# Grouping TensorE's rounds by shape in an eight-core two-block transformer kernel

## The chip, the cores and the metric
One Trainium2 chip, all 8 cores. Each core computes 64 of the 512 tokens and reads every weight for itself; the cores do not talk to each other. The metric is the device time in microseconds of the slowest core.

## The reference
Everything is fp32. Width 1024, 512 tokens, two blocks in a row.

The first block: `h = rms_norm(x)`, one projection to q, k, v (512 wide each, 8 heads of 64) and u (512 wide). q and k are normalised per head. Each token attends to a window of 8 rows x 16 columns of an 8 x 64 grid, with a bias per relative place. u goes through a multi-scale pool (means over 2, 4, 8 and 16 tokens) and a small product per group. Both together go through `w_out` (called out1), the residual is added, then `rms_norm` (norm2) and the gated feed-forward `(silu(h2 @ w_gate) * (h2 @ w_up)) @ w_down` (ffn1 and down1, 2816 wide).

The second block: `xn = rms_norm(h)`, one projection to q, k, v, three conv inputs cb, cc, cx and two gates. Attention is over a sliding window of 128 tokens with a sink per head, 8 query heads and 2 key heads. The conv branch is `cb * causal_conv(cc * cx)` with three taps. `merged = sigmoid(ga) * (attn @ w_attn) + sigmoid(gc) * (conv @ w_conv)`, then an output product (out2) and the residual. The second feed-forward is `up = causal_conv(hn @ w_up)` with three taps, `h + (silu(gate) * val) @ w_down`, and a last `rms_norm`.

## The kernel before
**Tokens.** A core owns 64 tokens (OWN). In the first block it also computes the 130 tokens before them (the halo), so its window WIN is 194 columns. In the second block, q and the conv branch need only 2 or 4 tokens ahead of its own (AHEAD).

**First block.** Weights are stationary, tokens stream. Each fp32 weight is split by hand: ScalarE copies it to a rounded high part w_hi (L1106), and the low part w_lo = w - w_hi is a subtraction on VectorE (L1427, the first 9 blocks of 128 columns) or GpSimd (L532, the other 7 blocks), unless the panel is in BY_VECTOR, when VectorE does both parts. A step is one matmul with w_hi (L607) and one with w_lo (L608). Weights come as panels of 16 blocks of 128 x 128, 1 MB each, 103 panels (numbers 0 to 102). Panels 8 to 11 are out1, 12 to 33 ffn1 (one panel for each of 22 tiles, gate and up), 34 to 44 down1. Three split panels fit in w_hi and w_lo. A panel is prepared, three panels ahead, where the code calls `prepare` for the last tile that uses the one before it in the same place: out1 tiles 1, 3, 5 and 7 call it for panels 11, 12, 13 and 14.

**First attention.** 16 units u, half a head each. The loop runs over u in 0 to 18: the score product of unit u (L766, 64 rows of contraction, 384 columns, in PSUM bank 4 + u % 2), three or four steps of the value and u projections (BESIDE), at three places the products with the values (L789), and the transposes of the probabilities of unit u - 3 (L775). VectorE adds the bias and takes the maximum (L1549), ScalarE the exponential (L1230), VectorE scales (L1559).

**From out1 to ffn1.** VectorE makes x1 (L1602, L1604), ScalarE and VectorE make the high and low part of its normalised chunks h1s (L1083, L1453). ffn1's tile 0 waits for each chunk; it takes chunks 0 to 5 of gate and of up, then chunks 6 and 7. Behind tile 0 TensorE makes the statistic of norm2; ScalarE takes the root (L1139), VectorE the reciprocal (L1422), and the takes of the tiles stand behind it. A tile fills two of four PSUM banks, so tile 2 waits until tile 0 is taken.

**Second block.** Here tokens are stationary and weights stream, 512 columns a matmul, in plain fp32 (each matmul is two passes and shows as two records). A round is what one panel is used for: an own round has four matmuls with the 64 own tokens (tile of 128 x 64, two side by side in the array, L863), a halo round four matmuls with 32 columns of tokens that begin with the tokens ahead (128 x 32, four side by side, L867). Quad 0 and quad 1 are 8 panels each (46 to 61); panels 62 to 65 are the branches, 66 to 69 out2, 70 to 91 the feed-forward in pairs of 4 panels (the last of 2), 92 to 102 the down-projection (L1071). Before, TensorE does own round k and then halo round k. Results are taken from PSUM, turned by four transposes (L871) and copied. The eight heads of the second attention lie between the rounds of quad 1: score products two by two (L896), then per head neg_max (L1549), exponentials (L1230, L1320), normalising (L1717, L1556, L1559), transposes (L905, L906) and a copy by ScalarE (L1314). ScalarE copies head h - 1 only after the exponential of head h.

**The weight queue.** All transfers are issued by SyncE in order. The ring has 3 slots, 8 from panel 13 on and 15 from panel 53 on; those seven are opened when down1 is done. A slot in the second block comes free with the round that increments quad_step, branch_step, out2_step or pair_step, and for quads and pairs that is the halo round:

```python
def quad_halo(q, k):
    for i in range(4):
        ins = halo_step(QUAD_BANKS[q][2], i, h1[:, k, ...], weight(...), k == 0, k == KC - 1)
    ins.then_inc(quad_step, 1)
```

Of the kernel before, what the change touches and what calls it, by code (L numbers as in the profile page):

```python
# [28 lines left out]
P = 128  # L29
# [3 lines left out]
KC = D // P  # L33
# [7 lines left out]
Q2 = F2  # L41
# [99 lines left out]
CONV_BANK, ATTENTION_BANK, BRANCH_HALO, PV_BANK, FFN_STAT, DOWN2_BANK, Y_STAT = 1, 4, 5, 7, 5, 2, 4  # L141

# [63 lines left out]
BY_VECTOR = [*range(FIRST["ffn1"] // PER_PANEL + PARTS, SPLIT1)]  # L206
# [15 lines left out]
def two_blocks(nc):  # L222
# [230 lines left out]
    with es, nc.Block() as block:  # L453
# [120 lines left out]
        def _(pe):  # L574
# [179 lines left out]
            def scores1(u):  # L754
# [5 lines left out]
                if u >= 2:  # L760
                    pe.wait_ge(read, u - 1)
                else:
                    pe.wait_ge(rooted, 3 + u)
# [29 lines left out]
            for u in range(UNITS + LAG):  # L793
                if u < UNITS:
                    scores1(u)
                for kind, i, k in BESIDE[u] if u < UNITS else []:
                    (values_step if kind == "v" else u_step)(i, k)
# [26 lines left out]
            for f in range(FC):  # L824
                n = TILE["ffn1"] + f
                open_tile(n)

                for e, i in [(e, i) for some in (range(KC - 2), range(KC - 2, KC)) for e in range(2) for i in some]:
                    if f == 0:
                        pe.wait_ge(h_lo, i + 1)  # L830
                    ins = split_step(ps[:, BANK_OF[n] + e, :], FIRST["ffn1"] + 2 * KC * f + e * KC, h1s[:, i, :, :], i,
                                     i == 0, i == KC - 1)
                ins.then_inc(mm_done, 1)
                if f == 0:
                    norm_stat("norm2", WIN)
# [63 lines left out]
            def turn2(h):  # L899
                pe.wait_ge(normed2, h + 1)  # L900
                if h:
                    pe.wait_ge(copied2, h)
                else:
                    pe.wait_ge(c2_ready, 2)
                pe.transpose(ps[:, TURN_BANK, 0:Q2], probs2[0:Q2, h % 4, 0:P], ident[0:Q2, 0:Q2])  # L905
                pe.transpose(ps[0:WIN - P, TURN_BANK, Q2:2 * Q2], probs2[0:Q2, h % 4, P:WIN], ident[0:Q2, 0:Q2])\  # L906
                    .then_inc(turned2, 1)
# [14 lines left out]
            for k in range(KC):  # L922
                quad_own(0, k)
                quad_halo(0, k)
# [3 lines left out]
            pe.wait_ge(quad_taken, 1)  # L928
            pe.wait_ge(rooted, STAT["mix"] + 1)
            turn(QUAD_TURNED[0], quad_tok[:, 0, 0, :], quad_turned)  # L930
            quad_own(1, 1)
            pe.wait_ge(quad_taken, 2)
            turn(QUAD_TURNED[2], quad_tok[:, 0, 2, :], quad_turned)
            pe.wait_ge(quad_taken, 3)
            turn(QUAD_TURNED[1], quad_tok[:, 0, 1, :], quad_turned)
            quad_halo(1, 0)
            quad_halo(1, 1)
            scores2(0)
            scores2(1)
            for k in range(2, KC):  # L940
                quad_own(1, k)
                if k == 7:
                    outputs2()
                else:
                    turn2((0, 1, 3, 4, 6)[k - 2])
                quad_halo(1, k)
                if k in (3, 5, 6):
                    turn2((2, 5, 7)[(3, 5, 6).index(k)])
                if k < 5:
                    scores2(2 * k - 2)  # L950
                    scores2(2 * k - 1)
# [77 lines left out]
            for p in range(PAIRS2):  # L1029
# [5 lines left out]
                for panel in range(panels):  # L1035
                    pair_own(p, panel)
                    if p:
                        pair_halo(p, panel)
                        if panel == 0:
                            turn_pair(p - 1)  # L1040
                    elif panel == 0:
                        pe.wait_ge(out2_taken, 2)
                        turn(STAT_BANK, f_tok[:, 1, :], x2_turned)
                    else:
                        if panel == 1:
                            pe.wait_ge(h2_halo, 1)
                        pair_halo(p, panel - 1)
                if p == 0:
# [879 lines left out]
```

## Time and profile before

| | |
|---|---|
| median of 3 runs | 487.03 us (486.63 to 487.28) |
| the profiled execution | 486.39 us |
| its span (first to last instruction, slowest core) | 484.3 us |
| spans of the eight cores | 480.5 to 484.3 us |
| PE (TensorE) busy | 452.8 us, 93% of the span |
| DVE (VectorE) busy | 271.1 us, 56% |
| ACT (ScalarE) busy | 219.0 us, 45% |
| POOL (GpSimd) busy | 49.8 us, 10% |
| DMA | 117.11 MB, mean 242 GB/s |

The profile is of one execution on its slowest core, here core 3. PE is the matmuls, PEld the weight loads, SPq is SyncE's queue of transfers. Busy shares are means over stages with different limits. The granted clock is the share of full speed that TensorE's clock had, 1.00 at 2.4 GHz and 0.50 at 1.2 GHz.

### The profile page before, as it was taken

The page shows a single profiled execution, that of the slowest core. Times are in us where ns is not written, and L with a number is a line of the kernel's source. Part 1 is how long each engine was busy: PE and PEld are TensorE (multiplying, and loading weights), DVE is VectorE, ACT ScalarE, POOL GpSimd, SP SyncE. Part 2 cuts the span into 40 slices and gives each one's busy share as a digit, 9 for nine tenths or more (in the row PEclk, how much of TensorE's full clock was granted, in tenths as well). Part 3 has the DMA queues.
Part 4 walks back from the last instruction along what each step waited for, and adds up shares of the span by engine and source line. Part 5 has one row for each costly group of instructions (what it writes and reads, how often), then busy time and mean ns, then how long its engine had stood idle before and what let it go on. Part 6 is the DMA issues. An engine that isn't in the chain of part 4 may idle for free.

```text
span 484.3 us, 7238 instructions; the slowest of 8 cores (480.5 to 484.3 us)
## 1 busy us (share of the span) xinstructions
PE 452.8 (93%) x2826; PEld 312.0 (64%) x2826; DVE 271.1 (56%) x527; ACT 219.0 (45%) x425; POOL 49.8 (10%) x42
## 2 busy tenths in 40 slices
PE   2995899997996999999999999999999999999994
PEld 2885766675895999999999999722333322222431
DVE  2587865578397988888885665301443113333320
ACT  3588632476365766766663644300442023111210
POOL 0323310067444000000000000000000000000000
PEclk9998899999798999999999999999999999999998
DMA  8994330342499859867565477599999999999930
GB/s 211 341 274 181 138 124 0 80 150 89 150 321 334 309 190 309 308 213 257 197 240 198 156 256 254 188 313 347 342 339 346 341 352 312 340 343 346 338 124 22
DMA packets 18093, 117.11 MB, mean 242 GB/s; under 512 B 2439, under 2 KB 3017, under 8 KB 4681
## 3 DMA queue, kind: packets, MB, share of 16 engines
q1 hardware_dynamic: 18061, 116.66, 71.2%
q8 instruction: 22, 0.36, 0.3%
q14 instruction: 10, 0.08, 0.1%
HBM read 116.39 MB, written 0.26 MB: 241 GB/s over the span
## 4 chain that ended last, share of the span: by engine, by line
PE 81%; DVE 6%; ACT 6%; DMA 3%; issue 2%; SPq 1%; DVEq 0%; ACTq 0%
PE ps L607 24%; PE ps L863 17%; PE ps L608 11%; PE ps L867 9%; PE ps L688 5%; PE ps L1071 4%; DMA ring<-weights 3%; PE ps L766 2%; ACT w_hi L1106 2%; PE ps L871 2%; DVE w_lo L1427 1%; PE ps L789 1%; DVE x L1604 1%; DVE sum_sq L1410 1%; PE ps L775 1%
## 5 line engine op out<-in xcount | busy, mean ns | idle before, releaser
L607 PE MATMUL ps<-h1s,w_hi 128*128 128x388 f32 x352 | 103.5, 365 | 4.8 <-DVE h1s L1453 4.8
L608 PE MATMUL ps<-h1s,w_lo 128*128 128x194 f32 x352 | 89.3, 254 | 0.0
L607 PEld LDWEIGHTS ps<-h1s,w_hi 128*128 128x128 f32 x352 | 66.8, 190 | 5.3 <-DVE h1s L1453 5.3
L608 PEld LDWEIGHTS ps<-h1s,w_lo 128*128 128x128 f32 x352 | 68.0, 193 | 0.0
L1106 ACT ACTIVATE w_hi<-ring 128x896 fp32r<-128x896 f32 (+2 forms) x50 | 51.0, 1043 | 1.2 <-DMA ring<-weights 1.2
L607 PE MATMUL ps<-g,w_hi 128*128 128x388 f32 x176 | 50.9, 362 | 0.0
L1427 DVE TENSOR_TENSOR w_lo<-ring,w_hi 128x1152 fp32r<-128x1152 f32 (+2 forms) x37 | 46.3, 1259 | 5.3 <-ACT w_hi L1106 5.2
L1427 DVE TENSOR_TENSOR w_lo<-late_ring,w_hi 128x1152 fp32r<-128x1152 f32 (+1 forms) x38 | 46.1, 1226 | 1.2 <-ACT w_hi L1106 1.2
L608 PE MATMUL ps<-g,w_lo 128*128 128x194 f32 x176 | 44.3, 252 | 0.0
L1106 ACT ACTIVATE w_hi<-late_ring 128x1152 fp32r<-128x1152 f32 (+1 forms) x40 | 41.2, 1050 | 0.0
L532 POOL TENSOR_TENSOR w_lo<-ring,w_hi 128x896 fp32r<-128x896 f32 x13 | 30.5, 2347 | 92.2 <-ACT w_hi L1106 92.0
L608 PEld LDWEIGHTS ps<-g,w_lo 128*128 128x128 f32 x176 | 33.6, 191 | 0.0
L607 PEld LDWEIGHTS ps<-g,w_hi 128*128 128x128 f32 x176 | 33.1, 188 | 0.0
L661 PE MATMUL ps<-w_hi,hks 128*128 128x512 f32 x64 | 22.4, 428 | 8.9 <-DVE w_lo L1461 8.9
L1230 ACT ACTIVATE probs<-probs,neg_max 96x384 f32<-96x384 f32 (+2 forms) x24 | 13.6, 565 | 25.7 <-DVE neg_max L1549 25.6
L1187 ACT ACTIVATE low<-ps 128x194 f32<-128x194 f32 (+1 forms) x24 | 7.8, 330 | 35.8 <-PE ps L608 31.6
L688 PE MATMUL ps<-w_hi,hks 128*128 128x512 f32 x64 | 23.6, 417 | 0.0
L607 PE MATMUL ps<-hws,w_hi 128*128 128x388 f32 (+1 forms) x64 | 23.1, 414 | 0.0
L1744 DVE COPY f_in<-ps 128x8 f32<-128x8 f32 (+1 forms) x12 | 1.4, 161 | 36.2 <-PE ps L871 36.2
L661 PEld LDWEIGHTS ps<-w_hi,hks 128*128 128x128 f32 x64 | 13.3, 208 | 12.2 <-DVE w_lo L1461 8.9
L1627 DVE TENSOR_TENSOR f_in<-ps,low 128x388 f32<-128x388 f32 x22 | 12.4, 562 | 13.1 <-PE ps L608 12.7
L863 PE MATMUL ps<-more_ring,h 128*64 128x512 f32 x80 | 19.4, 605 | 0.0
(245 smaller groups left out, 769.1 us busy)
## 6 DMA issues: line engine op xcount, KB each, us to landing
late_ring<-weights SPq DMA_DIRECT2D x40, 1024.0 KB, 10.4
ring<-weights SPq DMA_DIRECT2D x36, 1024.0 KB, 7.4
more_ring<-weights SPq DMA_DIRECT2D x23, 1024.0 KB, 21.4
last_slot<-weights SPq DMA_DIRECT2D x3, 1024.0 KB, 22.6
xk<-x_keys SPq DMA_DIRECT2D x3, 512.0 KB, 12.0
quad_tok<-quad_bias SPq DMA_DIRECT2D x1, 1536.0 KB, 11.9
bias<-rel_bias SPq DMA_DIRECT2D x1, 1470.0 KB
bias_late<-rel_bias SPq DMA_DIRECT2D x1, 882.0 KB
```

Source lines behind the costliest of these rows:

```text
L532: pool.tensor_tensor(w_lo[:, i % PARTS, c], of_panel(i)[:, c], bits(w_hi[:, i % PARTS, c]), ALU.subtract).then_inc(lo_rest, 1)
L607: pe.matmul(out[:, 0:2 * n], w_hi[:, slot, c], x, start=start, stop=False)
L608: return pe.matmul(out[:, 0:n], w_lo[:, slot, c], x[:, 0, :], start=False, stop=stop)
L661: ins = pe.matmul(bank(TILE["k"] + i), hks[:, k, e, t], w[:, slot, c], start=k == 0 and j == 0, stop=k == KC - 1 and j == 2)
L688: ins = pe.matmul(bank(n), hks[:, k, e, t], w[:, slot, c], start=k == 0 and j == 0, stop=k == KC - 1 and j == 2)
L863: return pe.matmul(ps[i * OWN:(i + 1) * OWN, b, 0:w.shape[-1]], x, w, start=start, stop=stop)
L867: return pe.matmul(ps[i * QUARTER:(i + 1) * QUARTER, b, 0:w.shape[-1]], x, w, start=start, stop=stop)
L1071: ins = pe.matmul(half_of_output(half), g2[:, f, :], weight(FIRST["down2"] + KC * f + 4 * half, 4), start=False, stop=f == FC - 1)
L1106: act.activation(w_hi[:, i % PARTS, c], of_panel(i)[:, c], ACT.Copy).then_inc(hi_done, 1)
L1230: act.activation(p, p, ACT.Exp, scale=-1.0, bias=neg_max[0:n, u % 4:u % 4 + 1], accum_out=exp_sum[0:n, u % 4:u % 4 + 1]).then_inc(done, 1)
L1427: return dve.tensor_tensor(w_lo[:, i % PARTS, c], of_panel(i)[:, c], bits(w_hi[:, i % PARTS, c]), ALU.subtract)
L1627: dve.tensor_tensor(x, banks(n, HIGH), low[:, HALVES[n] % 2, :, 0:WIN], ALU.add).then_inc(taken, 1)
```

## The change
The order of work on TensorE is changed in four places, and what feeds it follows.

1. First attention: scores of units u and u + 1 are issued together at even u, in two banks, after both earlier units were read.
2. From out1 to ffn1: tiles 0 and 1 of ffn1 are interleaved (chunks 0 to 5 of both, then chunks 6 and 7 of tile 0, the statistic, chunks 6 and 7 of tile 1). Panel 14 is prepared after the last chunk of h1s on ScalarE and VectorE. VectorE makes all of the low parts from panel 12 on (before: from panel 15 on).
3. Quads: all eight own rounds, then all eight halo rounds. Quad 0's tokens are turned in the middle of its halo rounds. The heads of the second attention all lie between own rounds 1 and 7 of quad 1, and their transposes alternate between two banks. VectorE makes the gated conv input before head 0.
4. Pairs: all own rounds of a pair, then the turns of the pair before, then all halo rounds.

The diff, with lines of context left out:

```diff
 CONV_BANK, ATTENTION_BANK, BRANCH_HALO, PV_BANK, FFN_STAT, DOWN2_BANK, Y_STAT = 1, 4, 5, 7, 5, 2, 4
+TURN_BANKS2 = QUAD_TURNED[0], QUAD_TURNED[2]
...
-BY_VECTOR = [*range(FIRST["ffn1"] // PER_PANEL + PARTS, SPLIT1)]
+BY_VECTOR = [*range(FIRST["ffn1"] // PER_PANEL, SPLIT1)]
...
                     pe.wait_ge(q_normed, u // 4 + 1)
-                if u >= 2:
-                    pe.wait_ge(read, u - 1)
-                else:
-                    pe.wait_ge(rooted, 3 + u)
...
+                if u % 2 == 0:
+                    pe.wait_ge(*((read, u) if u else (rooted, 4)))
...
             for u in range(UNITS + LAG):
-                if u < UNITS:
+                if u < UNITS and u % 2 == 0:
                     scores1(u)
+                    scores1(u + 1)
...
             split_tiles("out1", mix1, {i: (taken, n + 1) for i, n in made_by.items()}, list(made_by))
-            for f in range(FC):
+            def hidden_steps(f, chunks):
                 n = TILE["ffn1"] + f
-                open_tile(n)
...
-                for e, i in [(e, i) for some in (range(KC - 2), range(KC - 2, KC)) for e in range(2) for i in some]:
-                    if f == 0:
-                        pe.wait_ge(h_lo, i + 1)
-                    ins = split_step(ps[:, BANK_OF[n] + e, :], FIRST["ffn1"] + 2 * KC * f + e * KC, h1s[:, i, :, :], i,
-                                     i == 0, i == KC - 1)
-                ins.then_inc(mm_done, 1)
-                if f == 0:
-                    norm_stat("norm2", WIN)
+                if chunks[0] == 0:
+                    open_tile(n)
+                for e in range(2):
+                    for i in chunks:
+                        if f == 0:
+                            pe.wait_ge(h_lo, i + 1)
+                        ins = split_step(ps[:, BANK_OF[n] + e, :], FIRST["ffn1"] + 2 * KC * f + e * KC, h1s[:, i, :, :], i,
+                                         i == 0, i == KC - 1)
+                if chunks[-1] == KC - 1:
+                    ins.then_inc(mm_done, 1)
...
+            early, late = [*range(KC - 2)], [KC - 2, KC - 1]
+            hidden_steps(0, early)
+            hidden_steps(1, early)
+            hidden_steps(0, late)
+            norm_stat("norm2", WIN)
+            hidden_steps(1, late)
+            for f in range(2, FC):
+                hidden_steps(f, early + late)
...
                 pe.wait_ge(normed2, h + 1)
-                if h:
-                    pe.wait_ge(copied2, h)
+                if h >= 2:
+                    pe.wait_ge(copied2, h - 1)
...
                     pe.wait_ge(c2_ready, 2)
-                pe.transpose(ps[:, TURN_BANK, 0:Q2], probs2[0:Q2, h % 4, 0:P], ident[0:Q2, 0:Q2])
-                pe.transpose(ps[0:WIN - P, TURN_BANK, Q2:2 * Q2], probs2[0:Q2, h % 4, P:WIN], ident[0:Q2, 0:Q2])\
+                    pe.wait_ge(z_ready, 1)
+                b = TURN_BANKS2[h % 2]
+                pe.transpose(ps[:, b, 0:Q2], probs2[0:Q2, h % 4, 0:P], ident[0:Q2, 0:Q2])
+                pe.transpose(ps[0:WIN - P, b, Q2:2 * Q2], probs2[0:Q2, h % 4, P:WIN], ident[0:Q2, 0:Q2])\
...
                 quad_own(0, k)
+            for k in range(KC):
+                if k == KC // 2:
+                    pe.wait_ge(rooted, STAT["mix"] + 1)
+                    for i in range(2):
+                        pe.wait_ge(quad_taken, i + 1)
+                        turn(QUAD_TURNED[i], quad_tok[:, 0, i, :], quad_turned)
...
             quad_own(1, 0)
-            pe.wait_ge(quad_taken, 1)
-            pe.wait_ge(rooted, STAT["mix"] + 1)
-            turn(QUAD_TURNED[0], quad_tok[:, 0, 0, :], quad_turned)
-            quad_own(1, 1)
-            pe.wait_ge(quad_taken, 2)
+            pe.wait_ge(quad_taken, 3)
             turn(QUAD_TURNED[2], quad_tok[:, 0, 2, :], quad_turned)
-            pe.wait_ge(quad_taken, 3)
-            turn(QUAD_TURNED[1], quad_tok[:, 0, 1, :], quad_turned)
-            quad_halo(1, 0)
-            quad_halo(1, 1)
-            scores2(0)
-            scores2(1)
-            for k in range(2, KC):
+            for k in range(1, KC):
                 quad_own(1, k)
-                if k == 7:
-                    outputs2()
-                else:
-                    turn2((0, 1, 3, 4, 6)[k - 2])
+                if k >= 3 and k < 7:
+                    turn2(2 * k - 6)
+                    turn2(2 * k - 5)
+                if 2 <= k < 6:
+                    scores2(2 * k - 4)
+                    scores2(2 * k - 3)
+            outputs2()
+            for k in range(KC):
                 quad_halo(1, k)
-                if k in (3, 5, 6):
-                    turn2((2, 5, 7)[(3, 5, 6).index(k)])
-                if k < 5:
-                    scores2(2 * k - 2)
-                    scores2(2 * k - 1)
...
                     pair_own(p, panel)
-                    if p:
-                        pair_halo(p, panel)
-                        if panel == 0:
-                            turn_pair(p - 1)
-                    elif panel == 0:
+                    if p == 0 and panel == 0:
...
                         turn(STAT_BANK, f_tok[:, 1, :], x2_turned)
-                    else:
-                        if panel == 1:
-                            pe.wait_ge(h2_halo, 1)
-                        pair_halo(p, panel - 1)
-                if p == 0:
+                if p:
+                    turn_pair(p - 1)
+                else:
...
                     ins.then_inc(stat_done, 1)
-                    pair_halo(p, 3)
+                    pe.wait_ge(h2_halo, 1)
+                for panel in range(panels):
+                    pair_halo(p, panel)
...
                     norm_chunk("norm2", TILE["out1"] + m - 1, m - 1, x1, h1s[:, m - 1, 0, :], h_hi)
-                if m < KC:
+                if m < KC - 1:
                     prepare(TILE["out1"] + m)
+            prepare(TILE["out1"] + KC - 1)
...
                 .then_inc(c2_ready, 1)
-            act.wait_ge(quad_turned, 2)
+            act.wait_ge(quad_turned, 3)
...
                 act.wait_ge(turned2, h + 1)
-                act.activation(pt2[:, h, 0, :], ps[:, TURN_BANK, 0:Q2], ACT.Copy)
-                act.activation(pt2[0:WIN - P, h, 1, :], ps[0:WIN - P, TURN_BANK, Q2:2 * Q2], ACT.Copy)\
-                    .then_inc(copied2, 1)
+                b = TURN_BANKS2[h % 2]
+                act.activation(pt2[:, h, 0, :], ps[:, b, 0:Q2], ACT.Copy)
+                act.activation(pt2[0:WIN - P, h, 1, :], ps[0:WIN - P, b, Q2:2 * Q2], ACT.Copy).then_inc(copied2, 1)
...
                     add_square("norm2", WIN, m - 1)
-                if m < KC:
+                if m < KC - 1:
                     prepare(TILE["out1"] + m)
+            prepare(TILE["out1"] + KC - 1)
...
                 dve.wait_ge(quad_turned, 3)
+                dve.wait_ge(c2_ready, 2)
...
             dve.wait_ge(quads_landed, 16)
-            for i in (0, 2, 1):
+            for i in range(3):
...
             dve.wait_ge(turned, UNITS)
+            gated_input()
...
                                (scored2, turned2, read2))
-                if h == 2:
-                    gated_input()
```

## Rows read from the trace of the kernel before

**Rows 1.** The page, GB/s that the DMA engines moved, in 40 slices.
```profile
GB/s 211 341 274 181 138 124 0 80 150 89 150 321 334 309 190 309 308 213 257 197 240 198 156 256 254 188 313 347 342 339 346 341 352 312 340 343 346 338 124 22
```

**Rows 2.** The chain that ended last, second block: start us, us, what.
```profile
311.93 1.87 PE ps L863 x8
...
333.84 1.00 PE ps L867 x8
...
336.71 0.59 PE ps L871 x4
...
339.16 1.02 PE ps L871 x8
...
346.04 0.48 PE ps L896 x4
...
364.64 7.02 PE ps L863 x32
371.66 1.85 PE ps L867 x16
...
458.05 1.72 PE ps L1071 x8
...
460.35 17.34 PE ps L1071 x80
```

**Rows 3.** SyncE's issues of L479 in the second block: duration ns, first and last start.
```profile
L479 SPq DMA_DIRECT2D more_ring<-weights x23: 327/328/963, 306.1 to 444.6; - x23
```

**Rows 4.** The same chain, first attention.
```profile
91.35 0.81 PE ps L766 x2
```

**Rows 5.** Timeline of VectorE, first attention: start, us, operation, [idle before <-releaser].
```profile
98.72 0.56 DVE L1549 CUSTOM_DVE_ANT_0 probs<-ps,bias_late 98x384 f32<-98x384 f32 x1 [1.61 <-PE ps L766]
...
107.60 0.56 DVE L1549 CUSTOM_DVE_ANT_0 probs<-ps,bias_late 96x384 f32<-96x384 f32 x1 [1.33 <-PE ps L766]
```

**Rows 6.** Timelines of TensorE, VectorE and GpSimd, out1 to ffn1.
```profile
148.47 0.44 PE L607 MATMUL ps<-h1s,w_hi 128*128 128x388 f32 x1 [2.22 <-DVE h1s L1453]
...
153.61 0.44 PE L607 MATMUL ps<-h1s,w_hi 128*128 128x388 f32 x1 [2.58 <-DVE h1s L1453]
...
137.61 0.36 DVE L1604 TENSOR_TENSOR x<-x,low 128x194 f32<-128x194 f32 x1
...
146.05 1.91 DVE L1604 TENSOR_TENSOR x<-x,low 128x194 f32<-128x194 f32 x1
...
151.27 2.29 DVE L1453 SCALAR_TENSOR_TENSOR h1s<-x,vec,h1s 128x194 fp32r<-128x194 f32 x1
...
156.36 1.37 DVE L1422 RECIPROCAL rs<-rs 128x194 f32<-128x194 f32 x1 [2.53 <-ACT rs L1139]
...
150.68 2.65 POOL L532 TENSOR_TENSOR w_lo<-late_ring,w_hi 128x896 fp32r<-128x896 f32 x1 [2.94 <-ACT w_hi L1106]
```

**Rows 7.** Groups by form: count | busy us, mean ns | idle before.
```profile
L1427 DVE TENSOR_TENSOR w_lo<-late_ring,w_hi 128x896 fp32r<-128x896 f32 x18 | 19.5, 1085 | 0.0
```

**Rows 8.** The chain, two matmuls of one step in ffn1.
```profile
163.76 0.09 PE ps L608
163.85 0.20 PE ps L607
```

**Rows 9.** Timelines of VectorE and TensorE, heads 0 and 1 of the second attention.
```profile
342.66 0.41 DVE L1549 CUSTOM_DVE_ANT_0 probs<-ps,mask,neg_sink 66x194 f32<-66x194 f32 x1 [6.34 <-PE ps L896]
...
344.58 0.41 DVE L1549 CUSTOM_DVE_ANT_0 probs<-ps,mask,neg_sink 66x194 f32<-66x194 f32 x1
...
344.71 0.28 PE L905 MATMUL ps<-mats,probs 66*128 66x66 f32 x1 [0.33 <-DVE probs L1559]
```

**Rows 10.** Windows of TensorE: length, busy (count), granted clock, DMA share, GB/s.
```profile
113.00:120.00 7.00, 4.33 (x46) 0.99 0.27 109
120.00:126.60 6.60, 5.59 (x34) 0.50 0.14 36
...
153.60:157.60 4.00, 3.99 (x16) 0.57 1.02 320
```

## The prediction

> **What bounds the kernel now.** I read the page first. In its GB/s row the weight stream moves near 345 GB/s in every slice from about 315 to 460 us [rows 1]. So two things can hold the second block: TensorE (PE), or the stream. The chain of waits in order of time says which: from 311.93 us on it is PE almost alone [rows 2], and no wait for weights stands in it. The stream is not far behind. The last weight panel is issued at 444.6 us [rows 3], and the 124 GB/s of the slice from 460.1 us are 1.5 MB, so the stream ends near 464.4 [rows 1]. PE comes to that panel 1.7 us before the down-projection ends, which is at 458.05 + 1.72, a turn of 0.59 and 17.34, so 477.7 us [rows 2]; the use is at 476.0. That is a lead of 11.5 us, which a saving on PE uses up. One panel takes (464.4 - 308) / 50 = 3.13 us of stream, 308 being about when the panels issued from 306.1 us [rows 3] began to move.
>
> In the first block I looked where PE is not the whole chain: attention from its tenth unit on, where VectorE (DVE) has little idle time [rows 5], and the join of out1 and ffn1, where PE stands for 2.22 and 2.58 us and waits for h1s [rows 6].
>
> **Part 1, first attention.** One score product takes 0.81 us of the chain [rows 4]; 16 of them are 13.0 us. Issued in pairs, the two heads lie on different 64 rows of the array and in different banks. The nearest row is the second attention's pair (194 columns): 0.48 us for both [rows 2], less than four passes in a row would take at the 0.83 ns per column that own rounds show (7.02 us for 16 matmuls x 2 passes x 512 columns, two side by side, is 0.86; so 4 x 194 x 0.83 = 0.65 us). The pair therefore does overlap. For 384 columns I take 2 x 384 x 0.83 = 0.64 us plus the 0.16 us that the small pair shows beyond its two passes: 0.80 us per pair in place of 1.62, so 0.82 x 8 = 6.6 us of PE. Lower bound, if they did not overlap: 4 x 0.32 + 0.16 = 1.44, 1.4 us in all.
> Not all of it reaches the end. Up to unit 10 PE sets the pace (DVE waits 1.61 us for the scores there): 5 pairs, 4.1 us. After that DVE has one idle of 1.33 us, before unit 13 [rows 5]; the rest is its own work, so DVE can come earlier by 4.1 to 5.4 us; I take 4.6. The added wait (a pair needs both earlier scores read) holds the value and u steps behind it on PE, but those reads are done a slot earlier; nothing. The late bias moves with the value tiles and stays ahead of its use.
>
> **Part 2, out1 to ffn1.** GpSimd's three low parts for panels 12 to 14 go to DVE, 1.085 us each [rows 7]. That is not a loss: while GpSimd runs one (150.68, 2.65 us), DVE's last h1s takes 2.29 us, and beside the one before, a sum from SBUF takes 1.91, where the same sum at 137.61 takes 0.36 [rows 6]. Per panel 1.55 is saved for 1.085 spent, 0.45 us; twice before the chunks wanted. The preparation of panel 14 (1.35 us) also moves behind the last h1s. DVE's last h1s then ends near 149.4 us instead of 153.56.
> PE reaches chunk 5 of tile 0 at 146.2 us, waits until about 147.4 (it came at 148.47, less two times 0.45 and 0.15 for the rest of the queue), and then has 7 early steps of tile 0, 12 of tile 1, 4 late, the statistic, 4 late: 27 steps of 0.20 + 0.09 us [rows 8] and 0.15: 8.0, so 155.4. Tile 2 wants tile 0 taken. The statistic is out at about 154.3; root, reciprocal (1.37, [rows 6]) and take bring 156.8, the two short ones estimated at 0.5 each. Tile 2 starts there, 1.4 us of new idle. Before, tile 1 started near 155.4 with a granted 0.57 until 157.6 [rows 10], and its 16 steps took 4.6 + 1.1 and ended at 161.1. Gain 4.3 us; between 3.0 (another clock drop) and 5.0. From there the feed-forward is PE's own, 0.29 us a step, so the gain reaches the second block.
>
> **Part 3, quad 0.** A panel costs 1.87 own and 1.00 ahead when they alternate. In a row they cost less: 7.02 for four own panels, 1.85 for two ahead, so 1.715 and 0.85, and 0.15 for each change of shape [rows 2]. Eight panels: 13.7 + 6.8 + 2 x 0.15 = 20.8, plus two turns (1.02, and 0.15 to come back) = 22.0. Before: 22.9.
>
> **Part 4, quad 1 with the second attention.** Here the change costs. Before, heads went one by one between rounds, and quad 1 took 364.64 - 334.84 = 29.8 us [rows 2]. Now all eight heads lie between own rounds 1 to 6, with the order own, two probability turns, next score pair. DVE and ScalarE do a head in series, neg_max to neg_max 344.58 - 342.66 = 1.92 us; the first turn, at 344.71, comes 2.05 after its own neg_max and so some 2.74 after its scores (0.69 for them, the pair's 0.48 and the hops), with PE idle for 0.33 before it [rows 9]. The next pair waits for the second turn, so a round is 2.74 + 1.92 + 0.25 = 4.9 us, while PE's work in it is 1.87 + 0.48 + 2 x 0.26 = 2.9. PE idles 2.0 us in each of four rounds. Two rotating turn banks do not help, since the wait is for the normalised head, not the copy. Sum: own 0 and turn 2.46; own 1 and 2 3.58; four rounds 19.6 and 0.4 (estimate) for the convolution's work between heads; own 7 1.87; outputs 0.95; eight rounds ahead 7.0: 35.9 us. Gated_input before head 0, five short operations of some 1.6 us, and its new wait for ScalarE's copies lie under own 1 and 2; the heads stand behind it, but their scores come later still. So quads 0 and 1 take 57.9 in place of 52.7: **5.2 us lost**. Bounds: 3.9 if the heads run at 1.6 us, 6 if each copy is waited for too (0.2 a round).
> On top comes the clock. Before 120 us PE was busy 4.33 of 7.0 us in short pieces, none of its gaps long; it then ran 6.6 us at a granted 0.50, the 1.2 GHz level [rows 10]. Rounds with 2.9 of 4.9 us busy look like that. A slow round is own 3.7, scores 0.9, turns 0.9: 5.5 us, so each costs 0.6, and a drop that reaches the rounds behind costs half of its length. I take 1.5 us; bounds 0 and 3.5.
> The Trainium skill, "TensorE: Matmul & The Clock Gate", has two rules here. "HAM oscillation" names one long wait between bursts as what lowers the clock; no gap of this stretch is long, and by that rule the sum would be 1.5 us better. The trace does not agree: the gaps before 120 us were short too. "A second HAM failure mode" says that many short idles between groups of matmuls make the clock swing, which speaks against this change; the trace's drop at 120 us agrees, and by it the sum stands.
>
> **Part 5, pairs of the feed-forward.** Before 4 x 2.87 + 1.02 = 12.5 us a pair. Now 6.86 + 3.42 + 0.3 + 1.02 = 11.6; 0.9 x 4 = 3.6 us, with 0.65 for pair 0 and 0.3 for the last half pair 4.55. The turns wait for ScalarE's takes, finished under 6.9 us of own rounds.
>
> **The stream.** There are 15 slots, and they come free only in rounds ahead. Counting from quad 0's start (311.9): panels 53 to 60 are on their way, quad 0's rounds ahead free eight more slots by 22.0, and panel 68 lands at -0.8 + 15 x 3.13 = 46.2. The next slot comes with quad 1's first round ahead, 22.0 + 28.9 + 1.0 = 51.9. The stream stands for 6 us and some 2 of start. Panel 69 then lands near 57.0 and the last, 102, at 57.0 + 33 x 3.13 = 160.3 (157.3 at the 3.04 of the later slices). PE uses it at 476.0 - 311.9 + 5.2 - 4.6 = 164.7. Lead 4 to 7 us: hidden, just.
>
> **Sum.** -4.6 - 4.3 - 0.9 + 6.1 + 1.5 - 4.55 = **-6.7 us**. (Parts 3 and 4 are -0.9 and +6.1.) The profiled execution took 486.39 us (span 484.3 and 2.1 around it), the runs' median is 487.03; from this 480.3.
>
> **Rivals.**
> A, as summed: 478.3 to 482.3. Chance 0.56.
> B, slower: the clock stays at 1.2 GHz from the first of quad 1's rounds to its end. Own 7, outputs and the rounds ahead double (+9.8) and four rounds add 0.6 each (+2.4): 12.2 in place of 1.5, 491.0 us. It decides once low clock costs 8.2 us. For it: the drop at 120 us; against: there PE recovered as soon as work was dense. 0.11.
> C, the score gain stays on PE, because DVE and ScalarE are full from unit 10 or the pair does not overlap (1.4 us): about 483.5. For it DVE's thin idle, against it the 1.61. 0.15.
> D, more than taken: all 6.6 of the scores, 5.0 at ffn1, no clock drop: 480.3 - 2.0 - 0.7 - 1.5 = 476.1. 0.12.
> E, the hole in the stream is not hidden. It decides above 3.25 us per panel (3.13 + 4/33); each further 0.1 is 3.3 us, so 3.4 us gives 485. Against: 3.04 in the late slices. 0.06.
>
> **Chances.** A measurement of this kernel tells 0.2% (1.0 us) from no change. Faster: A, D, nearly all of C, most of E: 0.86. Same 0.03. Slower, B and the rest of E, 0.11. The range 476.5 to 485.0 leaves out B, half of D and the tails of C and E, 0.2.
>
> **What would show it.** Score pairs of 0.80 us and a first out1 matmul near 121 us; h1s done near 149.5 on the old scale, no idle over 1.5 us at tile 0; runs of 13.7 and 6.8 us in quad 0; in quad 1 idles of 0.4 and 1.7 us before the turns, released by DVE's probabilities, with a granted 0.50 in places; a gap in GB/s after it; pairs of 11.6 us. I am wrong if the heads run faster than 1.9 us, if the clock stays low in the rounds ahead, or if ring waits enter the chain.

## The result and the profile after

| | before | after |
|---|---|---|
| median, same chip | 487.27 us (486.63 to 488.50, 6 runs) | 503.06 us (501.82 to 504.75, 6 runs) |
| the profiled execution | 486.39 us | 502.60 us |
| spans of the eight cores | 480.5 to 484.3 us | 477.5 to 500.8 us |

The ratio is 1.033, with an interval of 1.030 to 1.035: the change makes the kernel slower by 15.8 us, where 6.7 us less was forecast.

The first view to read is the list of cores of the kernel after: span and mean granted clock of TensorE.

```profile
core 5: 500.8 us, clock 0.921
core 6: 477.5 us, clock 0.972
```

Cores 6 and 7 run the same program and are 4 us *faster* than their 481.6 and 482.1 us of before. Cores 2 to 5 are 22 us behind them. In each of the six executions of the changed kernel two pairs of cores or more (of 0 and 1, 2 and 3, 4 and 5, 6 and 7) look like core 5, and in one all four do. One execution each of the kernel before and of the experiments e5, e10, e12 and e14 is set aside below, since the four cores of one die had a mean clock of only 0.80 to 0.87 in it and ended 40 to 70 us late, which no edit explains.

So there are two questions: what did the edits do on a core like 6, and what holds core 5.

**A core that is not held back.** The chain of waits of the kernel after on core 6, second block: start us, us, what. L874 are own rounds, L878 halo rounds, L882 turns, L907 scores.

```profile
302.77 13.88 PE ps L874 x64
316.65 3.57 PE ps L878 x32
...
330.86 0.53 PE ps L907 x4
...
335.67 0.53 PE ps L907 x4
...
345.67 0.53 PE ps L907 x4
...
350.48 2.69 PE ps L874 x8
...
354.95 7.00 PE ps L878 x64
361.96 7.02 PE ps L874 x32
...
408.38 7.02 PE ps L874 x32
...
420.00 7.02 PE ps L874 x32
...
453.51 17.34 PE ps L1075 x80
```

Against [rows 2]: quad 0's own rounds 13.88 us (forecast 13.7), its halo rounds and two turns 8.16. The score pairs of quad 1's four middle rounds follow each other by 4.8 (to 335.67), 4.8 (to 340.47) and 5.2 us (to 345.67), and own round 7 follows 4.8 us behind the last (forecast 4.9). Quads 0 and 1 together take 361.96 - 302.77 = 59.2 us; the forecast was 57.9 and 1.5 for the clock, and before it was 52.7. A full pair of the feed-forward takes 11.6 us from own rounds to own rounds (408.38 to 420.00). No wait for weights stands in this chain.

The idle time in quad 1, timeline of TensorE on the same core:

```profile
333.42 0.28 PE L918 MATMUL ps<-mats,probs 66*128 66x66 f32 x1 [0.22 <-DVE probs L1564]
335.33 0.28 PE L918 MATMUL ps<-mats,probs 66*128 66x66 f32 x1 [1.57 <-DVE probs L1564]
```

These are the two idles per round that were forecast (0.4 and 1.7), with the forecast releaser: 1.8 us of stop in each round of 4.8. Three of the four rounds are so. The third, of 5.2 us, ran in good part at a granted 0.50, and its longer work covers all but 0.6 us of the idle time.

The first block, rows that answer to [rows 4 to 6]: the chain and the timelines of VectorE and TensorE on core 6.

```profile
87.12 0.82 PE ps L766 x4
...
142.40 0.41 DVE L1458 SCALAR_TENSOR_TENSOR h1s<-x,vec,h1s 128x194 fp32r<-128x194 f32 x1
...
150.66 0.45 PE L608 MATMUL ps<-h1s,w_hi 128*128 128x388 f32 x1 [1.38 <-DVE f_in L1633]
```

A pair of scores takes 0.82 us where one took 0.81 [rows 4], so two heads cost what one did. The last h1s takes 0.41 us instead of 2.29 [rows 6], and tile 2 waits 1.38 us for tile 0's take (forecast 1.4).

**A core that is held back.** The same chain on core 5:

```profile
355.50 7.07 PE ps L878 x64
362.57 8.56 PE ps L874 x32
...
414.52 4.34 PE ps L878 x32
```

Up to the branches core 5 is where core 6 is (362.57 against 361.96). From there the rows of matmuls are longer by one factor: 8.56 / 7.02 = 1.22, 4.34 / 3.57 = 1.22. That is no wait, since the rows have no idle time; it is the clock. TensorE in windows of the two cores: length, busy (count), granted clock, DMA share, GB/s.

```profile
core 5: us, PE busy (x), PEclk, DMA share, GB/s
336.00:340.00 4.00, 4.00 (x14) 0.58 1.03 346
...
346.00:353.00 7.00, 6.56 (x20) 0.51 0.57 227
357.00:361.00 4.00, 4.00 (x40) 1.00 0.49 182
361.00:363.00 2.00, 2.00 (x18) 0.91 1.03 311
...
372.00:480.00 108.00, 108.00 (x600) 0.81 0.84 293
```

```profile
core 6: us, PE busy (x), PEclk, DMA share, GB/s
340.47:345.67 5.20, 4.59 (x18) 0.67 0.99 356
342.00:344.00 2.00, 2.00 (x6) 0.50 1.07 381
352.00:354.00 2.00, 2.00 (x24) 0.50 0.00 0
...
363.00:368.00 5.00, 5.00 (x26) 1.00 1.00 310
```

Both cores fall to 0.50 twice in quad 1 and come back to 1.00. Then core 5, with 7.07 us of halo rounds without a stop just behind it, falls at some 362 us to a granted 0.81, which is neither of the two levels that the prediction reckoned with (1.00 and 0.50), and stays there for some 134 us, to its last matmuls. Its time from 362.57 to the end of its span is 138.2 us; core 6 takes 115.5 from 361.96. The difference, 22.7 us, added to the 480.3 that was forecast gives 503.0.

The page of the slowest core says it in one line, 40 slices of the span. The 9s of slices 30 and on, before the change, are now 8s:

```profile
PEclk9999899987999999999999999997888888888887
GB/s 199 328 299 150 179 73 8 212 88 87 311 329 345 274 328 225 244 226 203 244 169 238 183 191 320 335 346 340 113 308 326 349 346 353 354 321 286 101 0 21
```

The 113 GB/s is the forecast hole in the weight stream.

### The profile page after: what moved, and what is told of

Same layout as the page of the kernel before. It is cut to its first block, busy times and chain, and to the rows that moved or that the text cites. A ratio compares the mean times of both kernels' runs of the same rounds, so it can differ in the third digit from the quotient of the medians.

```text
span 500.8 us, 7238 instructions; the slowest of 8 cores (477.5 to 500.8 us)
## 1 busy us (share of the span) xinstructions
PE 465.3 (93%) x2826; PEld 320.2 (64%) x2826; DVE 269.1 (54%) x530; ACT 218.1 (44%) x425; POOL 42.1 (8%) x39
## 4 chain that ended last, share of the span: by engine, by line
PE 83%; DVE 7%; ACT 5%; issue 2%; DMA 1%; SPq 0%; DVEq 0%; ACTq 0%
PE ps L608 22%; PE ps L874 18%; PE ps L609 10%; PE ps L878 9%; PE ps L1075 5%; PE ps L662 5%; PE ps L689 5%; PE ps L882 2%; DVE w_lo L1432 2%; PE ps L789 2%; DMA ring<-weights 1%; ACT w_hi L1110 1%; PE ps L766 1%; PE ps L775 1%; DVE probs L1554 1%
## 5 line engine op out<-in xcount | busy, mean ns | idle before, releaser
L1432 DVE TENSOR_TENSOR w_lo<-ring,w_hi 128x1152 fp32r<-128x1152 f32 (+2 forms) x38 | 48.7, 1292 | 4.7 <-ACT w_hi L1110 4.4
L1432 DVE TENSOR_TENSOR w_lo<-late_ring,w_hi 128x1152 fp32r<-128x1152 f32 (+1 forms) x40 | 48.1, 1219 | 1.7 <-ACT w_hi L1110 1.7
L533 POOL TENSOR_TENSOR w_lo<-ring,w_hi 128x896 fp32r<-128x896 f32 x12 | 28.1, 2342 | 82.9 <-ACT w_hi L1110 82.8
L874 PE MATMUL ps<-more_ring,h 128*64 128x512 f32 x80 | 21.9, 703 | 0.0
L608 PE MATMUL ps<-hws,w_hi 128*128 128x388 f32 (+1 forms) x64 | 20.4, 377 | 0.0
L1369 ACT ACTIVATE f_in<-ps 128x512 f32<-128x512 f32 (+1 forms) x6 | 3.4, 563 | 37.2 <-PE ps L882 37.2
```

Of the source, the lines that this page charges most:

```text
L533: pool.tensor_tensor(w_lo[:, i % PARTS, c], of_panel(i)[:, c], bits(w_hi[:, i % PARTS, c]), ALU.subtract).then_inc(lo_rest, 1)
L608: pe.matmul(out[:, 0:2 * n], w_hi[:, slot, c], x, start=start, stop=False)
L874: return pe.matmul(ps[i * OWN:(i + 1) * OWN, b, 0:w.shape[-1]], x, w, start=start, stop=stop)
L1432: return dve.tensor_tensor(w_lo[:, i % PARTS, c], of_panel(i)[:, c], bits(w_hi[:, i % PARTS, c]), ALU.subtract)
```

## The experiments

What is to be explained is why 0.81 comes, and comes nearly always, in this kernel. The theories: the short stops of quad 1 among full-speed matmuls; the grouped rounds themselves; the drop to 0.50 ahead of it; the restart after the hole in the weight stream; the denser first block. Below, "held back" means that at least one pair of cores had a mean clock of 0.92 to 0.94 and ended some 20 us or more after the others. Of the 41 counted executions of the kernel before, none has it; 3 have a pair with a mean clock of 0.92 to 0.94 that ends only 8 to 11 us late (493.41, 495.02 and 496.10 us), as cores 0 and 1 do in the profile after, which had their 0.81 in the first block; where those three had theirs no trace shows. The experiments ran on four chips: e1 to e4 on one, e5 to e8 on a second, e9 to e12 on a third, e13 and e14 on a fourth, each with the kernel before beside them.

**The parts one by one.** e1 has only parts 1 and 2 of the change (first block), e2 only 3 and the order in the second attention, e3 only the pairs.

> The kernel before with parts 1 and 2 of the change alone (score pairs of the first attention; tiles 0 and 1 of ffn1 interleaved, low parts of panels 12 to 14 on VectorE). Theory T (the starts and stops of quad 1 throw the clock to a granted 0.81): no 0.81 in the second block, and the first block's gain alone, 9 us, so about 478. Rival D (denser work in the grouped rounds of the second block lowers the clock): the same, since no round is grouped. Rival F (the first block's changes bring the 0.81 on): it appears here too, and the time is over 495.

> The kernel before with parts 3 and 4 alone (quads' own rounds grouped, heads of the second attention between own rounds). T: granted 0.81 from some 8 us after quad 1's stops to the end on some pairs of cores, about 487 + 6.5 + 21 = 514; undisturbed cores about 6.5 us longer than before. D: if only the pairs' grouping matters, no 0.81 and 493 to 494. F: no 0.81, 493 to 494.

> The kernel before with part 5 alone (own rounds of a feed-forward pair grouped). T: no 0.81, 4.5 us saved, 482.7. D: granted 0.81 in the pairs, about 500. F: 482.7.

| | median us | ratio to before | held back |
|---|---|---|---|
| e1 | 478.26 | 0.980 (0.973 to 0.988) | 0 of 4 |
| e2 | 516.33 | 1.061 (runs of 513.82 to 518.29 us) | 6 of 6 |
| e3 | 481.84 | 0.988 (0.979 to 0.997) | 0 of 4 |

The loss comes with the quads and the heads between them. e3 shows that own rounds in groups of four panels for 100 us don't bring it, and e1 that a faster first block doesn't. In e2 the pairs alternate as before, and the 0.81 still holds to the last matmuls.

**The same grouping without the stops.** e4 keeps the whole change, and spreads the heads over quad 1 so that each turn comes two own rounds or more after its scores:

```diff
-                if k >= 3 and k < 7:
-                    turn2(2 * k - 6)
-                    turn2(2 * k - 5)
-                if 2 <= k < 6:
-                    scores2(2 * k - 4)
-                    scores2(2 * k - 3)
-            outputs2()
+                if k % 2:
+                    scores2(k - 1)
+                    scores2(k)
+                if k >= 3:
+                    turn2(k - 3)
             for k in range(KC):
                 quad_halo(1, k)
+                if k in (1, 3, 4):
+                    turn2((5, 6, 7)[(1, 3, 4).index(k)])
+                if k == 4:
+                    outputs2()
```

> The changed kernel, with only the order of heads in quad 1 altered: score pairs after own rounds 1, 3, 5 and 7, one head turned per own round from round 3 on, the last three between the rounds ahead, so that TensorE has no stop of over 0.5 us. T: no drop to 0.50 in quad 1, no 0.81 after it, quad 1 in about 27.5 us instead of 37: 470 to 471. D: the rounds are denser still, the 0.81 stays, about 494. F: the 0.81 stays, about 494.

> The version with the heads spread once more, for its ratio: 471 to 472, no 0.81 in its runs but for the disturbances that the kernel before has too; 0.968 of the kernel before.

Measured 471.80 us (4 runs), ratio 0.966 (0.959 to 0.974), and as e12 again 472.83, 0.968 (0.966 to 0.971). Held back: 0 of 4, and 1 of 5 (489.75 us). The chain of e4 on core 0 through quad 1:

```profile
320.39 1.87 PE ps L874 x8
...
324.71 0.48 PE ps L907 x4
325.19 3.59 PE ps L874 x16
328.77 0.48 PE ps L907 x4
...
345.64 2.71 PE ps L878 x24
348.35 7.02 PE ps L874 x32
```

PE follows PE with nothing between. Quad 1 takes 348.35 - 320.39 = 28.0 us, against 361.96 - 324.82 = 37.1 with the heads as the change has them (three rounds with 1.8 us of idle and one with 0.6 are 6.0 of the 9.1; the two stretches at 0.50 are in the rest). So the grouping by itself is not enough (1 of 9 in e4 and e12 together), and the order of the heads costs twice: its waits, and what comes with them.

Two milder forms: e7 keeps the change's heads but alternates quad 1's rounds again, so that a halo round lies in each wait; e8 issues the next pair of scores ahead of the two turns.

> The changed kernel with quad 1's rounds alternating as before (own k, ahead k), the order of its heads as in the change. The heads' loop stays 4.9 us per pair, TensorE has 3.9 us of work in it, so it stops for 1.0 us a round and not 2.0. Quad 1: 2.5 + 1.0 + own and ahead 1 and 2 5.7 + 4.9 x 4 + 2.9 + 0.95 = 32.7 us, against 37 measured in the changed kernel. If half the stops do not lower the clock: no 0.50 in quad 1, no 0.81, about 475. If any stops between rounds do: about 500.

> The changed kernel with the next score pair issued ahead of the two turns. The loop is then two heads of 1.92, 3.84 us, with 2.9 us of work: stops of 1.0 us a round. Quad 1 about 32.5 us. If stops of this size leave the clock: no 0.81 and 475. If not: 0.50 in quad 1, 0.81 after it, about 498.

e7: 476.76 us, ratio 0.977 (0.972 to 0.981), 1 of 4 held back. e8: 477.93, 0.978 (0.973 to 0.983), 0 of 3. Their stops are mostly of 0.8 to 1.4 us. e8 keeps every round grouped and as many pairs of heads between them as the change, so its 0 of 3 against 6 of 6 speaks for the length of the stops, on another chip. The held-back execution of e7 (499.71 us) is the profiled one. TensorE in windows of its core 0:

```profile
core 0: us, PE busy (x), PEclk, DMA share, GB/s
340.00:350.00 10.00, 7.87 (x50) 0.99 1.00 347
350.00:356.00 6.00, 5.75 (x30) 0.81 1.00 339
375.00:470.00 95.00, 95.00 (x538) 0.81 0.90 293
```

Here 0.81 comes at 350 us, inside quad 1, straight from 1.00, while the weights move at 347 GB/s. From 140 us on neither a drop to 0.50 nor a hole in the stream lies ahead of it, so neither is needed.

Where does the clock fall? On core 6 of the same execution a stop ends with a turn at 351.79 us; the chain and the windows there:

```profile
352.13 2.26 PE ps L874 x8
```

```profile
351.00:352.00 1.00, 0.21 (x2) 1.00 1.11 352
352.00:353.00 1.00, 1.00 (x6) 0.83 0.93 344
```

The fall comes as the own round does. On all ten cores that fall in the second block in the kept traces it comes near such a place. In e7 (cores 0, 1, 6, 7) it lies at most 0.5 us before or after the end of a stop of 0.9 to 1.3 us. In the kernel after (cores 2 to 5) and in e2 (cores 0, 1) it lies between 0.5 us before and 1.3 us after the point where quad 1's halo rounds give way to the branches' own rounds. That the change to own rounds is the trigger is not shown: cores 6 and 7 of the kernel after make it too and keep 1.00.

**One long stop.** e5 is e4 with one stop in quad 1's halo rounds: TensorE waits for ten memsets of GpSimd (0.8 us each). e6 has the same stop in ffn1.

```diff
+            for i in range(STOPS):
+                pool.memset(q_raw[:, :, :], 0.0).then_inc(stopped, 1)
+                pool.wait_ge(stopped, i + 1)
...
+                if k == 4:
+                    pe.wait_ge(stopped, STOPS)
```

> The version with the heads spread, with one added stop of TensorE between rounds ahead 3 and 4 of quad 1: it waits for ten memsets of GpSimd, each of an unused tensor, 7 to 10 us in all. Theory T1 (one drop of the clock and one return to dense rounds of the second block bring the 0.81 on): 0.50 at the stop, 0.81 soon after on some pairs of cores, about 472 + 10 + 18 = 500. Rival T2 (it takes the repeated swings of the changed kernel's quad 1): no 0.81, 481 to 483. Rival S (the weight stream's restart after its hole is the cause, not PE): no 0.81, since the stream's pause hardly changes; 481 to 483.

> The version with the heads spread, with the same stop ahead of tile 10 of ffn1 in the first block, where weights are stationary. T1 in its general form (any return from 0.50 to dense work): 0.81 from there, about 500 or more, since more work lies behind it. T1 for the second block's work alone, or T2: 0.50 at the stop, no 0.81, 481 to 483.

e5: 483.41 and 480.98 us, ratio 0.988 (0.982 to 0.995), not held back. e6: 481.74 us, 0.988 (0.984 to 0.993), 0 of 3. e5 on core 5, the stop in the timeline of TensorE and the windows around it:

```profile
359.60 0.37 PE L923 MATMUL ps<-mats,probs 66*128 66x66 f32 x1 [8.11 <-POOL q_raw L573]
```

```profile
350.00:360.00 10.00, 1.89 (x16) 0.69 0.99 339
360.00:366.00 6.00, 6.00 (x59) 0.66 1.00 339
375.00:460.00 85.00, 84.74 (x573) 1.00 0.97 330
```

A stop of 8.11 us brings 0.50 and a full restart into the same dense rounds, and then 1.00 to the end. One stop of this length didn't bring the 0.81 in the 2 executions of e5 or the 3 of e6.

**A row of short stops.** e9 is e4 with five stops of two memsets each, after own rounds 1 to 5 of quad 0, where nothing stopped before. e11 has two of them, e14 five of one memset, e10 has e9's five in ffn1, and e13 puts e9's five into the kernel before, whose own and halo rounds alternate.

```diff
+            for n in range(STOPS):
+                pool.wait_ge(stop_at, n + 1)
+                for i in range(2):
+                    pool.memset(q_raw[:, :, :], 0.0).then_inc(stopped, 1)
+                    pool.wait_ge(stopped, 2 * n + i + 1)
...
+                if q == 0 and 1 <= k <= STOPS:
+                    ins.then_inc(stop_at, 1)
+                    pe.wait_ge(stopped, 2 * k)
```

> The version with the heads spread, with five short stops of TensorE in quad 0, one after each of own rounds 1 to 5: PE signals GpSimd, which makes two memsets of 0.8 us, about 1.9 us of stop per 1.8 us of work. No head is there. Theory T2 (a row of short stops and starts among the second block's rounds brings the 0.81 on): 0.50 in quad 0, then 0.81 to the end on some pairs of cores in nearly all runs: 471.8 + 9.5 + 2 + 25 = 508. Rival H (the heads' own work, narrow turns and score pairs, is needed, or the pause of the weight stream): no 0.81, 482 to 484.

> The same five stops of 1.9 us in ffn1 of the first block, one after every eight steps of tiles 10 to 12 (2.3 us of work between them). If the rhythm alone brings the 0.81 on, whatever the work: over 505. If it takes the second block's rounds: 482 to 484, with a granted 0.50 there.

> As the five short stops in quad 0, with two of them. T2 with a count that matters: no 0.81, about 471.8 + 3.8 = 475.6 to 477. If two are enough: about 500.

> The kernel before (own and ahead rounds alternating in the quads, attention of the first block as it was) with the same five stops of TensorE of about 1.9 us between the rounds of quad 0 as in e9_five_stops, and nothing else changed. If a row of short stops among the second block's matmuls is enough, whatever the order of the rounds, the 0.81 comes late in most executions: some 487 + 9.5 + 22 = 519 us. If it needs own rounds grouped by shape as well, the time is the sum of the stops alone: some 497 us, within 3, and every core near its clock of before.

> e9_five_stops with each of its five stops cut from about 1.9 us to about 1.1 us; their number and places stay. If the number and place of the stops decide, the 0.81 still comes in most executions and the time is around 500 us. If their size decides, the time is e4_heads_spread's 472 plus five times 1.1 us: 477 to 479 us, with the 0.81 in few executions or none.

| | stops | place | median us | held back |
|---|---|---|---|---|
| e9 | 5 of 1.73 us | quad 0, grouped | 503.96 (481.74 to 507.39) | 3 of 4 |
| e11 | 2 of the same | quad 0, grouped | 476.65 | 1 of 4 |
| e14 | 5 of 0.93 us | quad 0, grouped | 478.50 | 0 of 3 |
| e13 | 5 of 1.73 us | quad 0, alternating | 497.90 | 0 of 4 |
| e10 | 5 of 1.72 us | ffn1 | 488.80 | 0 of 8 |

Ratios: e11 0.977 (0.974 to 0.979), e14 0.979 (0.976 to 0.982), e13 1.020 (1.016 to 1.024), e10 1.003 (1.001 to 1.004). The stops as TensorE's timelines show them, in e9, e14 and e13 in this order:

```profile
309.95 1.94 PE L882 MATMUL ps<-late_ring,xw 128*64 128x512 f32 x8 [1.74 <-POOL q_raw L575]
313.62 1.94 PE L882 MATMUL ps<-late_ring,xw 128*64 128x512 f32 x8 [1.73 <-POOL q_raw L575]
```

```profile
308.26 1.94 PE L881 MATMUL ps<-late_ring,xw 128*64 128x512 f32 x8 [0.93 <-POOL q_raw L574]
311.13 1.94 PE L881 MATMUL ps<-late_ring,xw 128*64 128x512 f32 x8 [0.93 <-POOL q_raw L574]
```

```profile
319.59 1.06 PE L875 MATMUL ps<-late_ring,xw 128*32 128x512 f32 x8 [1.73 <-POOL q_raw L574]
324.25 1.06 PE L875 MATMUL ps<-late_ring,xw 128*32 128x512 f32 x8 [1.73 <-POOL q_raw L574]
```

An own round takes 13.88 / 8 = 1.74 us, so a stop in e9 costs 313.62 - 309.95 - 1.74 = 1.93 us and one in e14 311.13 - 308.26 - 1.74 = 1.13, idle time and refilling. Beside e12 on the same chip, 1 of 5, e9 makes the loss out of nothing but stops: e4's 472 and 9.7 us of stops are 481.7, which is its one execution at full clock (481.74); the other three stand at 502 to 507, each with one pair of cores at a mean clock of 0.92 to 0.93. That one execution is the profiled one, so no trace shows where the three fell. It does show that the row of stops need not bring the expected 0.50; on core 0, in the middle of the stops:

```profile
316.00:320.00 4.00, 1.94 (x8) 1.00 0.98 330
```

e14 speaks for the length of a stop: half as long, and only their sum is paid (472 + 5 x 1.13 = 477.7). e13 speaks against stops being enough by themselves: 488.93 + 9.0 us, the price of the stops alone. Its stops come every 4.66 us with 2.9 us of work between, which is nearly the rhythm of the changed kernel's quad 1 (4.8 us, 1.8 of them idle in two pieces), where 6 of 6 were held back. What differs from e9 in the quads is that e9's work between stops is own rounds alone, and the halo rounds come in a block behind. e9 also has the changed first block and pairs; e2, held back without them, makes these an unlikely reason.

e10's stops, in ffn1, lie 4.3 to 6.3 us apart and bring another answer, one that neither of the expected times covers (482 to 484, or over 505). The granted clock on its page, with 6s in slices 17 and 18 (194 to 219 us) where stretches are at 0.50 (the stops cost 488.8 - 472.8 = 16 us there instead of 9.7), and 9s behind:

```profile
PEclk9998999986999999669999999999999999999998
```

**What stays open.** These counts are small: 3 of 4 in e9 against 0 of 4 in e13 or 0 of 3 in e14 can be chance for one such comparison. With the 6 of 6 of the changed kernel and of e2, whose rounds have nearly e13's rhythm, the role of the grouping is hard to put down to chance; that of the stops' length rests on e14, e7 and e8 (1 of 10 together) against e9, e2 and the changed kernel (15 of 16). But the chip is a rival here that was not tested: e13 and e14 ran on a chip where no kernel with grouped rounds and long stops ran, and e5 to e8 on another such. Against it speaks that on the chip of e13 the kernel before has a pair at a mean clock of 0.93 in one execution (495.02 us), and on that of e5 to e8 e7 has the late 0.81 once. The two comparisons on one chip are e2 against e1, e3 and e4 (6 of 6 against 0 of 12), and e9 against e12 (3 of 4 against 1 of 5). Why a stop among own rounds matters more was not settled. And the late 0.81 can come without such stops: 1 of 5 in e12, though 0 of 41 in the kernel before.

## Why the prediction was wrong

**Scores, -4.6: right.** 0.82 us a pair (0.80 taken, with 0.83 ns per column; the working beside it comes to 0.86, and with that the pair is 0.82). On core 6 the first out1 matmul starts at 119.59 us, 4.0 earlier than on that core before.

**out1 to ffn1, -4.3: right in mechanism, a little less in size.** Last h1s on core 6 ends 142.81, 8.3 earlier than before, 4.0 of which are the scores'. Quad 0 starts on average over the cores at 302.7 us (cores 2 to 7) against 310.2: 7.5 gained of 8.9; e1 has 301.9, so 8.3, and 8.6 in its median. All of this lies inside the stated bounds.

**Quad 0, -0.9: right.** 22.05 us on core 6, forecast 22.0.

**Quad 1, +6.1: right.** Rounds of 4.8 to 5.2 us, idles of 0.22 and 1.57. The two quads were to cost 59.4 with 1.5 us for the clock, and did cost 59.2.

**The clock, +1.5: this is the step that failed.** Two stretches at 0.50 came as forecast, and on core 6 they cost some 2.0 us, in part elsewhere than forecast: 0.4 us in one of the head rounds, 0.8 in own round 7 (2.69 us instead of 1.87), 0.8 in the outputs behind it (353.17 to 354.95, 0.95 forecast). On cores 6 and 7 that was all. But the term had the bounds 0 and 3.5, and on the cores that set the time it was 1.5 and 22.7 us more. Its size came from the two levels that [rows 10] show; a granted 0.81, which no row of before has over a long stretch, was not among the cases. Rival B had the right sign and the wrong form: it had the clock low *in* quad 1 and recovering with dense work, 491.0 us. Here the dense work after the stops is where the clock falls, and it does not come back.

The Trainium skill, "TensorE: Matmul & The Clock Gate", Part 1, "Seeing it yourself", has a note on a peak-current limiter that takes a die to 13/16 of 2.4 GHz, 1.95 GHz, once a third core of it runs dense matmuls. The level agrees with the 0.81 of core 5's rows. The trigger doesn't: in the profiled execution all eight cores had a granted 1.00 through the dense matmuls from 200 to 300 us, and what fell were pairs of cores, with cores 6 and 7 never. Had the level been priced as a rival, the price would have been near: the dense work behind quad 1 is 113.1 us in the kernel before, and 16/13 - 1 = 0.23 of it is 26 us, an estimate from the page's figure, where 22.7 were measured.

**Pairs, -4.55: right.** 11.6 us a pair as forecast; from the branches to the end of the down-projection core 6 takes 470.85 - 361.96 = 108.9 us, before 477.69 - 364.64 = 113.1, so 4.2 gained, and e3 alone gained 5.0.

**The stream: right.** On core 6 the stream stands at 75 GB/s for a slice, and the last panel is on its way from 441.6 us; no wait for it is in the chain.

So the sum was right to within 2 us on the two cores that kept their clock in the profiled execution (spans of 477.5 and 478.5 us, with 2.1 around them 479.6 and 480.6, against 480.3), and the time of the kernel was not theirs.

## What to carry to other kernels

Stops of TensorE can have a price beyond their length. A row of stops of nearly 2 us among grouped own rounds, ahead of a long dense stretch, cost some 20 us or more here in 15 of 16 executions (the change, e2, e9), where stops of half the length, one stop of 8 us, or the same row among alternating rounds mostly cost their own time. So where independent work is put next to a chain of VectorE and ScalarE, spread the chain's steps so that TensorE never waits for it: e4, with the same grouping and the same work, is at 472 us, 15 us better than the kernel before and 31 better than the change.

In the profile, read the list of cores with their clocks before anything else, and compare the rows of a core that kept its clock with those of one that didn't; a common factor on rows without idle time, with a lower granted clock in the windows, is the clock and not the schedule.

## What the runs showed of the hardware

- A granted clock of 0.81 for some 134 us, to the last matmuls, on both cores of a pair at once (two such pairs, cores 2 to 5, in the profiled execution, from some 362 us on core 5). TensorE's work takes 1.22 times as long in it.
- Cores 0 and 1 had it in the same execution in the first block, from about 20 to about 175 us, and came back to 1.00; they end at 488.4 and 485.1 us, 9 us behind cores 6 and 7. So it does end, but in the traces of the change, e2 and e7 no core that fell in the second block came back to 1.00 while its dense matmuls lasted.
- On all ten cores that fell in the second block in these traces, the fall lies near a change to own rounds: from halo rounds (0.5 us before to 1.3 after) or at a stop (within 0.5 us of its end).
- Two score products of 64 rows each, issued together into two banks: 0.82 us for 384 columns, 0.81 for one alone [rows 4].
- A sum from SBUF by VectorE that takes 1.92 us beside GpSimd's low part takes 0.36 when GpSimd is idle; the last h1s 0.41 instead of 2.29 [rows 6].
